# Turning the feed-forward input blocks by DMA instead of on TensorE, in an eight-core attention and SwiGLU layer

**Profile.** The page is one execution under the profiler, slowest core; times in us unless marked ns, Lnnn a source line. Parts: engine busy times, 40 slices in busy tenths (PEclk is TensorE's granted clock), DMA queues, the critical chain, the costliest instruction groups (busy, mean ns, idle before and its releaser), DMA issues.

```text
span 3658.7 us, 54485 instructions; the slowest of 8 cores (3652.3 to 3658.7 us)
## 1 busy us (share of the span) xinstructions
PE 3559.7 (97%) x20901; PEld 1829.7 (50%) x20901; DVE 1060.0 (29%) x2383; ACT 1034.6 (28%) x1633; POOL 189.1 (5%) x345
## 2 busy tenths in 40 slices
PE   6999999999988999999999999999999999999999
PEld 2555555566655666644444444444444444444444
DVE  3333223466666445345501001000012010010003
ACT  2222221577886666633310000000011000000001
POOL 0000001000010000000000000010010000001000
PEclk8999999999999999999999999999999999999999
DMA  8533325243361512376244444464188444446542
GB/s 202 130 96 114 102 88 120 78 106 82 88 149 46 113 40 49 63 199 221 58 72 78 75 76 77 73 104 81 31 165 236 86 78 79 75 70 116 86 76 104
DMA packets 182156, 364.18 MB, mean 100 GB/s; under 512 B 72400, under 2 KB 110160, under 8 KB 172080
## 3 DMA queue, kind: packets, MB, share of 16 engines
q0 software_dynamic: 46560, 177.53, 28.1%
q1 hardware_dynamic: 126128, 149.62, 13.8%
q10 hardware_dynamic: 9216, 33.56, 3.0%
HBM read 455.64 MB, written 73.47 MB: 145 GB/s over the span
## 4 chain that ended last, share of the span: by engine, by line
PE 93%; DMA 2%; DVE 2%; issue 1%; ACT 1%; SPq 1%; DVEq 0%; ACTq 0%; POOLq 0%
PE bank L88 92%; DVE arena L109 1%; ACT arena L94 1%; DMA arena<-xT 1%; PE bank L91 1%; SPq L121 1%; DVE arena L103 0%; DMA arena<-s_ots 0%; DVE bank L103 0%; DMA s_ktf<-arena 0%; DMA arena<-x_own 0%; DMA s_ots<-arena 0%; DMA arena<-w_fk 0%; DVE arena L100 0%; ACT arena L97 0%
## 5 line engine op out<-in xcount | busy, mean ns | idle before, releaser
L88 PE MATMUL bank<-arena 128*128 128x512 bf16 (+4 forms) x20388 | 3540.7, 335 | 81.7 <-ACT arena L94 20.8
L88 PEld LDWEIGHTS bank<-arena 128*128 128x128 bf16 (+1 forms) x20388 | 1801.5, 98 | 1802.7 <-issue 134.6
L94 ACT ACTIVATE arena<-bank 128x1024 bf16<-128x1024 f32 (+1 forms) x496 | 390.9, 790 | 1234.5 <-PE bank L88 1229.2
L94 ACT ACTIVATE arena<-arena 128x512 bf16<-128x512 f32 (+6 forms) x266 | 196.8, 742 | 1046.7 <-DVE arena L103 621.0
L94 ACT ACTIVATE arena<-bank,arena 128x512 bf16<-128x512 f32 (+4 forms) x712 | 384.0, 635 | 293.4 <-PE bank L88 256.9
L103 DVE TENSOR_TENSOR arena<-arena,bank 128x512 bf16<-128x512 f32 x176 | 121.2, 688 | 1077.7 <-PE bank L88 1077.7
L103 DVE TENSOR_TENSOR arena<-bank,arena 128x512 f32<-128x512 f32 (+3 forms) x204 | 140.1, 690 | 687.8 <-PE bank L88 644.3
L109 DVE SCALAR_TENSOR_TENSOR arena<-arena 128x128 bf16<-128x128 f32 (+5 forms) x583 | 248.4, 484 | 62.8 <-ACT arena L94 53.6
L109 DVE SCALAR_TENSOR_TENSOR arena<-bank,arena 128x512 f32<-128x512 f32 (+2 forms) x208 | 148.4, 726 | 121.9 <-PE bank L88 104.1
L100 DVE COPY arena<-bank 128x512 bf16<-128x512 bf16 (+4 forms) x147 | 78.6, 538 | 201.3 <-PE bank L88 151.3
L103 DVE TENSOR_TENSOR bank<-bank,arena 128x512 f32<-128x512 f32 (+3 forms) x256 | 115.6, 494 | 65.3 <-PE bank L88 64.1
(11 more groups left out here) (33 smaller groups left out, 132.4 us busy)
## 6 DMA issues: line engine op xcount, KB each, us to landing
arena<-w_gate POOLq DMA_DIRECT2D x88, 512.0 KB, 5.1
arena<-w_up POOLq DMA_DIRECT2D x88, 512.0 KB, 5.1
arena<-w_down POOLq DMA_DIRECT2D x88, 512.0 KB, 5.3
arena<-xT ACTq DMA_DIRECT2D x64, 512.0 KB, 3.9
arena<-x_own SPq DMA_DIRECT2D x16, 1024.0 KB, 12.3
out<-arena SPq DMA_DIRECT2D x15, 1024.0 KB, 3.9
s_ktf<-arena SPq DMA_DIRECT2D x64, 128.0 KB, 2.0
s_vf<-arena SPq DMA_DIRECT2D x32, 256.0 KB, 2.0
```

The source lines that it names most:

```text
L88: return self if self.e is None else self.e.matmul(out, lhsT=lhsT, rhs=rhs, start=start, stop=stop)
L94: return self if self.e is None else self.e.activation(**kw)
```

**Starting point.**

- Median of 3 runs: 3659.44 us
- Profiled execution, its own time: 3660.26 us
- Its span, slowest core: 3658.7 us
- Spans of the eight cores: 3652.3 to 3658.7 us
- Granted TensorE clock: 0.994 to 0.995
- TensorE busy: 3559.7 us (97%)
- VectorE, ScalarE busy: 1060.0 us, 1034.6 us
- Chain that ended last: TensorE, DMA, VectorE: 93%, 2%, 2%
- TensorE transposes (L91), whole run: 41.4 us in 513 instructions
- ScalarE copies out of turned banks (L97): 30.5 us in 32 instructions

**Task.**

```python
mixed = concatenate([rms_norm(o_mla, g_out_mla), rms_norm(o_fox, g_out_fox)])
x = x + mixed @ w_out                      # output projection, residual
h2 = rms_norm(x, g_ffn_norm)
x = x + (silu(h2 @ w_gate) * (h2 @ w_up)) @ w_down
return rms_norm(x, g_final_norm)
```

**Modification.** The 16 row blocks are turned by DMAs with the transpose flag, issued by SyncE, each on its own wait for the normalised block; TensorE's transposes and ScalarE's copies of them are gone. `hn2` is free again when its DMA has landed. ScalarE issues the residual stores and the loads of the later `x1` rows. SyncE loads the gain `g_ffn` behind the last stores and two more row loads. The first matmuls of the projection wait for VectorE's last attention output only where they use banks 4 and 5. The first pass takes three weight chunks of half 0, and then three of half 1, before it goes on with both halves (two before).

```diff
@@ mixer_schedule
-    def transposes(j):
-        put("tr", j=j, uses=[one(), one()])
     for j in (2, 3):
-        transposes(j - 2)
         put("hn", j=j)
     for j in range(4, 16):
         ...
         put("hn", j=j)
-        transposes(j - 2)
     for tg in range(2):
-        head = 2 if tg == 0 else 4
+        head = 3 if tg == 0 else 4
         ...
-            if tg == 0 and ui == 1:
-                transposes(14)
-                transposes(15)
@@ TensorE
-            pe.wait_ge(*dv_at.at(("out", 63)))
             pe.wait_ge(*ac_at.at(("exp", UNITS[-1]["id"])))
             ...
                     b = mix_bank(d["use"])
+                    if d["use"][2] is None and d["use"][0] in (4, 5):
+                        pe.wait_ge(*dv_at.at(("out", 63)))
             ...
-                elif kind == "tr":
-                    j = d["j"]
-                    pe.wait_ge(*dv_ff.at(("hn", j)))
-                    for half in range(2):
-                        mix_bank(d["uses"][half])
-                        for kq in range(8):
-                            k = half * 8 + kq
-                            m = pe.transpose(bf_bank(d["uses"][half][0])[:, kq, :], hn2[j % 2][:, k * 128:(k + 1) * 128], identb)
-                        m.then_inc(*pe_ff.up(("tr", j, half)))
             ...
                     if tg == 0:
-                        pe.wait_ge(*ac_ff.at(("h2T", 8 + tt * 4 + 3)))
+                        for j in (8 + tt * 4 + 2, 8 + tt * 4 + 3):
+                            pe.wait_ge(*l_turn[j % 2].at(j))
@@ ScalarE
                 if kind == "hn":
                     j = d["j"]
                     ac.wait_ge(*dv_ff.at(("res", j)))
+                    if j < 8:
+                        ac.dma_start(X1S[j], x1[j]).then_inc(*l_xw[j].landed(("x1s", j)))
                     ...
-                elif kind == "tr":
-                    ...
+                    if 1 <= j < 9:
+                        ac.wait_ge(*l_xw[j - 1].at(("x1s", j - 1)))
+                        ac.wait_ge(*dv_ff.at(("hn", j - 1)))
+                        a = j - 1
+                        ac.dma_start(x1[j - 1], x_own[a * 128:(a + 1) * 128, :]).then_inc(*l_xw[j - 1].landed(("x", j + 7)))
@@ VectorE
                     if j >= 2:
-                        dv.wait_ge(*pe_ff.at(("tr", j - 2, 1)))
+                        dv.wait_ge(*l_turn[j % 2].at(j - 2))
@@ SyncE
-            sp.dma_start(gffn, g_ffn.partition_broadcast(128)).then_inc(*l_gff.landed("g"))
             for e in LAST_TR:
                 last_store(e)
             x_load(4)
             x_load(5)
+            sp.dma_start(gffn, g_ffn.partition_broadcast(128)).then_inc(*l_gff.landed("g"))
             ...
+            def turn(j):
+                i = j % 8
+                sp.wait_ge(*dv_ff.at(("hn", j)))
+                if j >= 8:
+                    sp.wait_ge(*s_h2[i // 4].at("h2"))
+                sp.dma_start(h2T[:, i // 4, :, i % 4 * 128:(i % 4 + 1) * 128], hn2[j % 2].rearrange("t (k d) -> t k d", k=16), transpose=True).then_inc(*l_turn[j % 2].landed(j))
+
             for j in range(16):
-                sp.wait_ge(*dv_ff.at(("res", j)))
-                if j < 8:
-                    sp.dma_start(X1S[j], x1[j]).then_inc(*l_x1[j].landed(("x1s", j)))
+                if j >= 1:
+                    turn(j - 1)
                 if j % 2 == 1 and j < 13:
                     sp.wait_ge(*pe_ff.at(("mixed", j)))
                     OT_load((j + 3) // 2, 1)
                     OT_load((j + 3) // 2, 0)
-                if 1 <= j < 9:
-                    sp.wait_ge(*l_x1[j - 1].at(("x1s", j - 1)))
-                    sp.wait_ge(*dv_ff.at(("hn", j - 1)))
-                    x_load(j + 7)
-                if j in (6, 10):
-                    sp.wait_ge(*ac_ff.at(("h2T", j - 3)))
+                if j in (5, 8):
+                    for k in ((2, 3) if j == 5 else (6, 7)):
+                        sp.wait_ge(*l_turn[k % 2].at(k))
                     sp.dma_start(H2S[j // 8], h2T[:, j // 8]).then_inc(*s_h2[j // 8].landed("h2"))
+            turn(15)
```

More of the change, by code:

```diff
@@ L118, in memset, with dma_start @@
         return self if self.e is None else self.e.memset(ap, v)
-    def dma_start(self, out, in_):
-        return self if self.e is None else self.e.dma_start(out=out, in_=in_)
+    def dma_start(self, out, in_, **kw):
+        return self if self.e is None else self.e.dma_start(out=out, in_=in_, **kw)
 def blk_n(m, ty):
@@ L810, in build_program @@
         l_gff, l_gfi, l_x1, l_h2 = sig("l_gff"), sig("l_gfi"), sigs("l_x1_", 8), sigs("l_h2_", 2)
-        s_h2 = sigs("s_h2_", 2)
+        s_h2, l_turn, l_xw = sigs("s_h2_", 2), sigs("l_turn", 2), sigs("l_xw", 8)
         l_OTp = [sigs("l_OT%d_" % i, 2) for i in range(2)]
@@ L839, in build_program @@
                 MIX_READER[d["use"][1]] = ac_ff
-            elif d["kind"] in ("tr", "down", "downi"):
+            elif d["kind"] in ("down", "downi"):
                 for use in d["uses"]:
-                    MIX_READER[use[1]] = ac_ff if d["kind"] == "tr" else dv_ff
+                    MIX_READER[use[1]] = dv_ff
         LAST_LATENT = max(d["use"] for d in ATT if d["kind"] in ("v", "kn", "qn", "qp"))
@@ L1574, in dve_program @@
                     dv.wait_ge(*ac_ff.at("rstd_att"))
-                    dv.wait_ge(*l_x1[j % 8].at(("x", j)))
+                    dv.wait_ge(*(l_x1 if j < 8 else l_xw)[j % 8].at(("x", j)))
                     dv.wait_ge(*pe_ff.at(("mix", j, ct, half)))
```

**Effect.** New time over old: 1.007, so slower.

The kernel after the change takes 3689.93 us (median of five runs, the lowest 3676.95 us), against 3659.44 us before. The ratio is 1.007, with a 95% interval of 1.0057 to 1.0083: slower, outside the forecast range of 3642 to 3674 us. The medians here hold some executions in which one die ran more slowly; every ratio leaves those out.

A forecast was written before the change was run, and what follows sets the result against it. TensorE, busy 97% of the run, was taken to bound the stretch, the projection's waits running through its matmuls. The sum was 3659.4 - 14.2 - 2.7 + 4 + 1.5 = 3648 us, range 3642 to 3674.

The forecast's parts named there:

- The transposes leave TensorE, 14.2 us, all on the path: Output projection: taking each block's 16 transposes off TensorE saves 16 times 0.89 or 14.2 us, all on the path.
- The wait of 2.66 us ahead of the gate products ends: Start of gate products: TensorE's 2.66 us idle for ScalarE's copies of the last transposes ends, covered by three first-half chunks.
- The early release of the first products brings nothing: Projection start: 2.08 us of idling goes, but all eight banks fill sooner and wait for the same residual loads; counted nothing.
- The mixed blocks come later, 4 us: Projection: SyncE asks for the second pair of mixed blocks behind norm and turn, 3 us later or more; charged 4 us.
- the stores are out of that queue in exchange: SyncE's queue: moving the stores out was set against the mixed blocks' delay and the 0.5 MB ahead of them.
- Other contention, 1.5 us: DMA queues: a charge of 1.5 us for contention other than the mixed blocks' delay.
- A turn under 9.4 us, taken from a plain load of 512 KB: Projection: no row showed a turning DMA; the nearest, a plain 512 KB load, took 9.4 us, under a block's 13.8 us.
- The strongest way to the other side: Projection: serial turns of about 15 us end near 1872, second half of first products some 25 us later, 3685 us.

**Why the prediction was wrong.**

The forecast was 3648 us, and 62% for faster by over 0.2%; the kernel became slower by 0.7%. The main cause: the DMAs that turn the blocks were made to run beside a second hardware queue, ScalarE's, full of 1 MB stores and loads in 7.4 KB packets. There a turn, 2,080 packets of some 250 bytes, took 36 us to land where it takes 4.4 us alone, and held SyncE for 15.8 us of issue; TensorE idled 28.55 us for the mixed blocks behind it and 6.38 us for banks. With the stores and row loads back in SyncE's queue, the turns unchanged, the idle for the mixed blocks was 5.48 us and the stretch from the end of the attention to the fourth gate product was 9.6 us shorter than before the change, not 17.7 us longer. With the two queues kept and the mixed blocks asked for ahead of the turn, that idle was 1.6 us and the stretch 1.2 us longer than before. So the long idle took both, a slow turn and an urgent load behind it.

**The transposes leave TensorE, 14.2 us, all on the path.** This held. The projection's blocks now follow one another without the 0.89 us piece, and in the kernel with only blocks 8 to 15 turned by DMA the stretch was 5.6 us shorter than with all of them turned on TensorE, 7.1 us of transposes less 1.5 us of waiting for a bank.

**The wait of 2.66 us ahead of the gate products ends.** This held: no idle stands there after the change. It is the third chunk of half 0 that ends it, and not the DMA: with the turns put back on TensorE and all else as changed, the wait was gone too.

**The early release of the first products brings nothing.** This held nearly: the 2.08 us of idling at the start went, and the bank wait 20 us later grew from 0.78 to 2.26 us in the kernel after the change and to 4.04 us in the one with the turns back on TensorE.

**The mixed blocks come later, 4 us.** This is the step that failed, with the words "the stores are out of that queue in exchange" at its root. (The load in question is that of the third pair, blocks 4 and 5, not the second; the times read for it are right.) That the turn stands ahead of these loads was seen, and so was that it can be issued only behind the norm, at 1630.29 us. But moving the stores out was counted as relief, and it was the harm. The term measured 26.6 us (28.55 less the 1.93 of before), against 4. With the stores back in SyncE's queue, ahead of the turn, it measured 3.6 us (5.48 less 1.93): the charge fits the arrangement that the change gave up.

**Other contention, 1.5 us.** It measured 6.4 us of idling for banks, and the low clock after the two long idles, 1.2 us after the first and, at 20 matmuls in the 6.0 us from 1745 us, 1.7 us after the second. Before the change such a loss stood ahead of the gate products, 15 matmuls in 4.6 us, or 1.4 us.

So the sum by what was measured: -14.2 - 2.7 + 26.6 + 6.4 + 1.5 for the clock (1.2 + 1.7 - 1.4) = +17.6 us, and the stretch grew by 17.7 us. The early release (2.1 us less at the start, 1.5 us more at the bank) is left out; with it the sum is 17.0 us.

**A turn under 9.4 us, taken from a plain load of 512 KB.** The bound fails beside ScalarE's queue. Size was the wrong likeness: two plain loads of that size were 256 packets of 4 KB (1788.9 to 1795.6 us), one turn 2,080 small ones. Whether the small packets or the transposing make the turn slow beside another queue was not tried. The strongest way to the other side, turns of 15 us each in a row and 3685 us, had the right object and about the right time by another path: not 16 slow turns, but chiefly two stops, the first because plain loads stood behind a turn. 23% for slower was too little for an operation of which the trace had no row.

On how two queues share an engine, the Trainium skill, "DMA: Bandwidth & Descriptors", section "Queues, rings and completion order", says that each engine goes round the queues it has work for and drains one packet from each. While the first turn was issued, the trace leans that way: SyncE's queue moved 0.27 MB and ScalarE's 2.52 MB. But it isn't one for one as the profile counts packets, 1,068 of the turn for 593 of the two other queues. And from 1716 to 1721 us, with work in both queues, 293 small packets and 18 large ones passed and only 41 GB/s moved, where a turn alone moved about 210 GB/s; taking turns doesn't explain that. The Trainium skill, "Advanced Engine Details and Errata", section "X-Bar Transpose (TRN2)", calls transposing DMAs as fast as plain ones. By the trace this does not hold here even when quiet: 0.52 MB landed in 4.4 us, where a 1 MB store of an output block landed in 3.9 us.

What stays open: by what mechanism the two queues slow each other, and how much of it is sharing. And the time after the change varied, 3676.95 to 3690.09 us in four of its five runs, against 1 us before; the kernel with only blocks 8 to 15 turned by DMA stayed within 2.3 us. That it is the overlap of turns and stores that varies was not tried.

**What to carry to other kernels.**

A transposing DMA is to be priced by what runs in other queues at that time, and not by its bytes; put the large transfers in the same queue, ahead of it in order (the idle was 5.5 us, not 28.5), or place it where the other hardware queue is empty (nobody waited). Before moving transfers "out of the way" to a second queue, ask which small or urgent transfer will now run beside them. And a DMA whose issue can take over 10 us should not stand ahead of the load that TensorE needs next.

**What the runs showed of the hardware.**

- The issue of one transposing DMA held SyncE's queue for 1.36 us (quiet) up to 23.8 us (beside traffic in ScalarE's queue); a plain one behind a quiet turn took 0.3 to 0.5 us.
- Beside 0.44 MB of weight loads in GpSimd's queue (1823 to 1830 us) a turn landed in 5.1 us, against 4.3 to 4.4 us alone and 36.2 us beside ScalarE's queue.
- A 512 KB turn alone used 37.1% of the 16 DMA engines for 7.4 us, 2.7 us of all of them.
- From 1640 to 1680 us, with turns and stores side by side, the DMA share was 1.10 and 206 GB/s were moved; before the change the same stretch had 0.84 and 266 GB/s.
